# Reordering the group steps of the branch stage of a hybrid encoder layer

## The chip, the cores and the metric

The kernel runs on one core of one Trainium2 chip. The metric is the device time of one execution in microseconds (us). All times below come from executions of this program on the chip: three timed ones, and one profiled one whose trace is read here. The core has five engines that run side by side, each through its own instructions in order, and wait for one another by semaphores: TensorE (PE), VectorE (DVE), ScalarE (ACT), GpSimd (POOL) and SyncE (SP, which here only issues transfers).

## What is computed

One encoder layer over 2048 tokens of width 1024: a norm, one input projection, windowed attention on half of the width and a recurrent block on the other half, an output projection, and a mixture of experts. What matters here is the norm, the two branch products and the recurrent block:

```python
h = rmsnorm(x, ln1[l])
proj = h @ w_in[l]
xr = proj[..., c_v:c_x]
gr = proj[..., c_x:]
xc = centred_depthwise_conv(xr, conv_w[l], conv_b[l])
lru = bidirectional_rglru(xc, lru_wa[l], lru_ba[l], lru_wi[l], lru_bi[l], lru_lambda[l])
lru = (lru * jax.nn.gelu(gr.astype(jnp.float32))).astype(x.dtype)

# in bidirectional_rglru, for each direction
r, i = sigmoid(xb @ w_a + b_a), sigmoid(xb @ w_i + b_i)
log_a = -LRU_C * r * softplus(-lam)
a = exp(log_a)
u = sqrt(-expm1(2.0 * log_a)) * i * xc
h = scan(h = a * h + u)
```

## The kernel before

The layer is a sequence of stages; the change touches the first, `stage_branches`, and in it the loop over eight groups of 256 tokens. Tokens come in tiles of 128 (index `u`, two to a group), the branch width of 1024 columns in eight blocks of 128 (`jj` 0 to 3 make `xr`, 4 to 7 make the gelu's input), the recurrent width of 512 in four blocks (`j`, `LC = 4`). Each engine runs its own `step(g, ...)` for g = 0 to 7, written out in Python; the order of calls in it is the engine's order of work, and nothing else sets it. In step g four things are in hand: the products of group g (`proj`), the middle part of group m = g - 1 (`front`: gelu, convolution, gates, decays), the end of group k = g - 2 (`back`: root, input product, forward scan), and the norm of the two tiles of group g + 1 (`following`).

**TensorE** (lines 1287 to 1310, not touched): for each `jj` 24 matmuls of 128x128 by 256 columns (the product is made of three parts of split numbers), then, behind `jj` 1, eight transposes of tile 2g + 2 (`transpose_x`, L1258), behind `jj` 5 those of tile 2g + 3, and behind each of `jj` 4 to 7 the eight gate matmuls `gate_products(m, j)` (L1279). It waits in three places: at `jj` 0 for the split rows of group g (`h_ready`, written by VectorE's `low_h`); at `jj` 4 for the first gelu of group m, which frees the PSUM bank (`gelu_done`); and in `gate_products(m, j)` until the sigmoids of block j - 1 have read the two PSUM banks S_ps (`gates_f`, `gates_b`), and until the convolution of block j is there.

**ScalarE** in step g of the kernel before, in order: `square_x(2g+3)`, which waits for the transfer of that tile; `copy_xr(g, 0)` (L638, moves xr out of PSUM); `root(k)` (L652); `high_h(2g+2)` (L610, the rounded half of the transposed tile); `gelus(m)` (two, L646); `copy_xr(g, 1)`; `square_x(2g+4)` (L601), which waits for its tile; `gate(m, 0)`, `gate(m, 1)` (four sigmoids each, L662 and L664); `high_h(2g+3)`; `gate(m, 2)`, `gate(m, 3)`; the decays (four exp, four tanh, a square). Root, gelu, sigmoid and exp each have a load of a function table (ACT_TABLE_LOAD) ahead of them. `gate(m, 0)` overwrites what the end of group k still reads, so it waits for `u_ready`, which VectorE's `inputs(k)` sets:

```python
def gate(m, j):
    if m and j == 0:
        act.wait_ge(var_ready, m)
        act.wait_ge(u_ready, m)
```

**VectorE** in step g: `conv(m, 0)` (halo copy L945, then L957, L961), `inputs(k)` (L968, needs root), `mean_x(2g+3)` (L866), `low_h(2g+2)` (L877), `norm_x(2g+3)` (L871), `conv(m, 1)`, which needs `copy_xr(g, 1)`; in step 0 the chain of small operations `log_decays` (L898 to L912), whose first part needs an exp of ScalarE that stands behind `square_x(4)` there; `scan_forward(k)` (L984), `mean_x(2g+4)`, `low_h(2g+3)`, `norm_x(2g+4)`, then the products of the gates. GpSimd takes the -1/2 power between `mean_x` and `norm_x`.

**SyncE** issues the transfers of a step in order, each with its waits ahead of it: `store_h(2g+2)` (L389: two stores of 512 KB, waits for `h_ready`), `load_x(2g+4)` (L384: 512 KB, waits until the tile of two before has been transposed), the store of the gelus (L395), the store of the forward scan, `store_h(2g+3)`, `load_x(2g+5)`, and the two stores of the backward gates. Step 0 has `store_h(0)` and `store_h(1)` just ahead of it.

The names in the rows: `junk<-x_in` is square_x, `x_pad<-J_ps` copy_xr, `u_t<-u_t,tiny` root, `h_area<-T_ps` high_h on ACT and low_h on DVE, `gel<-J_ps` gelus, `r_f`, `xi_f`, `r_b`, `xi_b` the gates, `u_t<-u_t,xi_f` inputs.

Of the kernel before, what the change touches and what calls it, by code (L numbers as in the profile page):

```python
# [104 lines left out]
def stage_branches(nc, io, scr, keep, w_lo_tail, w_out_raw, w_out_in):  # L105
# [4 lines left out]
    with ctx:  # L110
# [3 lines left out]
        def sem(name):  # L114
            sems.append(nc.alloc_semaphore(name))
            return sems[-1]
# [151 lines left out]
        xi_ready = sem("xi_ready")  # L268
# [111 lines left out]
        def _(sp):  # L380
            def load_x(u):
                if u >= 2:
                    sp.wait_ge(xT_done, u - 1)
                sp.dma_start(x_in[:, u % 2, :], io["x"][u * P:(u + 1) * P, :]).then_inc(x_loaded[u % 2], 16)  # L384

            def store_h(u):
                sp.wait_ge(h_ready, u + 1)
                for n, name in enumerate(("h_hi", "h_lo")):
                    sp.dma_start(scr[name][u * P:(u + 1) * P, :],  # L389
                                 h_area[u // 2 % 2][:, n, u % 2, :].bitcast(F32)).then_inc(h_stored[u // 2 % 2], 16)  # L390
# [34 lines left out]
            def step(g, proj, front, back, following):  # L425
                if not proj:
                    return
                if g == NGRP - 1:
                    sp.wait_ge(branch_mm, 2 * LC * g)
                    sp.wait_ge(h_stored[0], 64 * NGRP // 2)  # L430
                    load_h(0, 0)
                    load_h(1, 1)
                if following:
                    store_h(2 * g + 2)
                    if 2 * g + 4 < NT:
                        load_x(2 * g + 4)
                if front:
                    sp.wait_ge(gelu_done, 2 * g)
                    store_group("gelu", gel[:, :, :], g - 1, gel_stored)
                if back:  # L440
                    sp.wait_ge(scanned, LC * (g - 1))
                    store_group("h_fwd", h_f[:, :, :], g - 2, hf_stored)
                if following:
                    store_h(2 * g + 3)
                    if 2 * g + 5 < NT:
                        load_x(2 * g + 5)
                if front:
                    sp.wait_ge(gates_b, 2 * LC * g)
                    store_group("r_back", r_b[:, :, :], g - 1, rb_stored)
                    sp.wait_ge(xi_ready, 2 * g)  # L450
                    store_group("xi_back", xi_b[:, :, :], g - 1, xib_stored)
# [144 lines left out]
        def _(act):  # L596
# [37 lines left out]
            def copy_xr(g, pair):  # L634
                act.wait_ge(branch_mm, 2 * LC * g + 2 * pair + 2)
                if g >= 2:
                    act.wait_ge(conv_done, LC * (g - 1))
                nc.scalar.copy(x_pad[:, g % 2, 2 * pair:2 * pair + 2, LEFT:LEFT + GRP],  # L638
                               J_ps[pair][:, :].rearrange("p (c n) -> p c n", n=GRP)).then_inc(xr_copied, 1)
# [10 lines left out]
            def root(n):  # L650
                wait(act, var_ready, n + 1)
                nc.scalar.activation(u_t[:, :, :], u_t[:, :, :], ACT.Sqrt, bias=tiny[:, 0:1]).then_inc(root_ready, 1)  # L652
# [5 lines that stand above are left out]
                    act.wait_ge(rb_stored, 16 * m)  # L658
                    act.wait_ge(xib_stored, 16 * m)
                for d, (r, i, done) in enumerate(((r_f, xi_f, gates_f), (r_b, xi_b, gates_b))):  # L660
                    act.wait_ge(gate_mm, 2 * (LC * m + j) + d + 1)
                    nc.scalar.activation(r[:, j, :], S_ps[d][:, 0:GRP], ACT.Sigmoid,  # L662
                                         bias=params[:, j, BA + d:BA + d + 1]).then_inc(done, 1)
                    nc.scalar.activation(i[:, j, :], S_ps[d][:, GRP:2 * GRP], ACT.Sigmoid,  # L664
                                         bias=params[:, j, BI + d:BI + d + 1]).then_inc(done, 1)
# [25 lines left out]
            def step(g, proj, front, back, following):  # L691
                m, k = g - 1, g - 2
                if not proj:
                    return
                if g == 0:
                    act.wait_ge(set_up, 6)
                if following:
                    square_x(2 * g + 3)
                copy_xr(g, 0)
                if back:  # L700
                    root(k)
                if following:
                    high_h(2 * g + 2)
                if front:
                    gelus(m)
                copy_xr(g, 1)
                if following and 2 * g + 4 < NT:
                    square_x(2 * g + 4)
                if g == 0:
                    act.wait_ge(soft_abs, 1)  # L710
                    nc.scalar.activation(soft[:, 1, :, :], soft[:, 0, :, :], ACT.Exp, scale=-1.0).then_inc(soft_exp, 1)
                if front:
                    gate(m, 0)
                    gate(m, 1)
                if following:
                    high_h(2 * g + 3)
                if g == 0:
                    for c in range(DC):
                        act.wait_ge(qkv_in[c], 16)
                        nc.scalar.activation(kv_hi[:, c, :], kv_raw[:, c, :], ACT.Copy,  # L720
                                             scale=ln1_col[:, c:c + 1]).then_inc(kv_hi_ready, 1)
                if front:
                    gate(m, 2)
                    gate(m, 3)
                    forward_decays(m)
# [137 lines left out]
        def _(dve):  # L863
# [101 lines left out]
            def inputs(n):  # L965

                wait(dve, root_ready, n + 1)
                nc.vector.tensor_tensor(u_t[:, :, :], u_t[:, :, :], xi_f[:, :, :], ALU.mult).then_inc(u_ready, 1)  # L968
# [7 lines left out]
            def scan_forward(k):  # L976
                dve.wait_ge(u_ready, k + 1)
                if k == 0:
                    dve.wait_ge(set_up, 6)
                if k:  # L980
                    dve.wait_ge(hf_stored, 16 * k)
                    dve.wait_ge(carried, k)
                for j in range(LC):
                    nc.vector.tensor_tensor_scan(h_f[:, j, :], a_t[:, j, :], u_t[:, j, :], carry_f[:, j:j + 1],  # L984
                                                 ALU.mult, ALU.add).then_inc(scanned, 1)
                dve.wait_ge(scanned, LC * (k + 1))
                nc.vector.tensor_copy(carry_f[:, :, None], h_f[:, :, GRP - 1:GRP]).then_inc(carried, 1)
# [8 lines left out]
            def step(g, proj, front, back, following):  # L996
                m, k = g - 1, g - 2
                par = g % 2
                if not proj:
                    return  # L1000
                if front:
                    conv(m, 0)
                if back:
                    dve.wait_ge(xi_ready, 2 * k + 2)
                    inputs(k)
                if following:
                    mean_x(2 * g + 3)
                    low_h(2 * g + 2)
                    norm_x(2 * g + 3)
                if front:  # L1010
                    conv(m, 1)
                if g == 0:
                    log_decays()
                if back:
                    scan_forward(k)
                if front:
                    nc.vector.tensor_copy(x_pad[:, par, :, 0:LEFT], x_pad[:, 1 - par, :, GRP:GRP + LEFT]).then_inc(halo, 1)
                    dve.wait_ge(halo, 3 * m + 3)
                if following:
                    if 2 * g + 4 < NT:  # L1020
                        mean_x(2 * g + 4)
                    low_h(2 * g + 3)
                    if 2 * g + 4 < NT:
                        norm_x(2 * g + 4)
                if g == 0:
                    for c in range(DC):
                        dve.wait_ge(kv_hi_ready, c + 1)
                        nc.vector.scalar_tensor_tensor(kv_lo[:, c, :], kv_raw[:, c, :], ln1_col[:, c:c + 1],
                                                       kv_hi[:, c, :], ALU.mult, ALU.subtract).then_inc(kv_ready, 1)
                if front:  # L1030
                    gated_inputs(m)
                    variance(m)
# [1450 lines left out]
```

## Time and profile before

| | us |
|---|---|
| median of three timed executions | 1918.94 |
| lowest and highest of them | 1917.8, 1922.18 |
| the profiled execution | 1913.18 |
| its span, first to last instruction | 1911.6 |
| the stretch from the first tile's products to the last gates of group 6 | 34.7 to 298 |

In the rows PE is TensorE's matmuls, DVE VectorE, ACT ScalarE, SPq the queue of SyncE. L638 is line 638 of the kernel before. In a timeline the columns are the start in us from the span's start, the duration in us (of all together where rows are merged, "x8"), engine, line, operation, out<-in, and in square brackets the time that the engine stood idle just before and what ended that idle time. The instructions of an engine overlap by up to 0.1 us, so that a start to the next start is a little less than a duration. PEclk is the clock granted to TensorE as a share of full speed (2.4 GHz); a value of 0.5 is 1.2 GHz.

### The profile page before, as it was taken

What the parts mean: (1) busy time and instruction counts of PE and PEld (TensorE: products, weight loads), DVE (VectorE), ACT (ScalarE), POOL (GpSimd) and SP (SyncE); (2) the same over time, 40 slices, a digit from 0 to 9 for tenths busy, and PEclk for the clock granted to TensorE, in tenths of its full rate; (3) what the DMA queues carried; (4) which work ended last, traced back from release to release, by engine and by line L of the source; (5) the groups of instructions that cost most, each with busy time, mean ns of one, the idle gap of its engine ahead of it and who ended that gap; (6) DMA issues with size and microseconds to landing.
All of it is one profiled execution on the core that took longest, in us unless ns stands there. A gap on an engine that the chain in (4) does not pass through costs nothing. (4 is left out here: it accounts for less than half of the span.)

```text
span 1911.6 us, 32343 instructions
## 1 busy us (share of the span) xinstructions
PE 1740.0 (91%) x10567; PEld 1518.1 (79%) x10568; DVE 1100.9 (58%) x1800; ACT 1068.1 (56%) x1704; POOL 371.2 (19%) x448
## 2 busy tenths in 40 slices
PE   6988997799999996999926999999999999999997
PEld 5888896588888875888825888888888888888886
DVE  4454454566666673333543866888857567564551
ACT  3565675756666562111122866888857666565561
POOL 1000001122222222000072222222222222222221
PEclk9999998899999997999967999999999999999998
DMA  8333434643333316655555987999987879677651
GB/s 296 137 133 144 155 154 100 220 133 133 130 127 128 108 56 202 218 200 184 176 155 177 333 284 253 357 367 364 369 269 261 277 253 325 204 241 231 191 182 28
DMA packets 172584, 394.48 MB, mean 206 GB/s; under 512 B 17961, under 2 KB 44033, under 8 KB 172513
## 3 DMA queue, kind: packets, MB, share of 16 engines
q1 hardware_dynamic: 155448, 350.81, 52.1%
q0 software_dynamic: 16960, 42.92, 9.1%
q8 instruction: 33, 0.54, 0.1%
q14 instruction: 23, 0.18, 0.0%
q10 hardware_dynamic: 120, 0.03, 0.0%
HBM read 309.49 MB, written 93.90 MB: 211 GB/s over the span
## 5 line engine op out<-in xcount | busy, mean ns | idle before, releaser
L2259 DVE TENSOR_TENSOR ring_w_lo<-ring_raw,ring_w_hi 128x1024 fp32r<-128x1024 f32 x380 | 444.6, 1218 | 120.8 <-ACT ring_w_hi L2209 120.8
L2209 ACT CAST ring_w_hi<-ring_raw 128x1024 fp32r<-128x1024 f32 x372 | 370.7, 1047 | 0.0
L2327 PE MATMUL moe_U_ps<-ring_w_hi,moe_x_hi 128*128 128x256 f32 x752 | 215.0, 286 | 0.0
L2331 PE MATMUL moe_U_ps<-ring_w_hi,moe_x_lo 128*128 128x256 f32 x752 | 211.6, 281 | 0.0
L2330 PE MATMUL moe_U_ps<-ring_w_lo,moe_x_hi 128*128 128x256 f32 x752 | 211.1, 281 | 0.0
L1300 PE MATMUL J_ps<-h_area,w_hi 128*128 128x256 f32 x512 | 154.3, 301 | 10.8 <-ACT gel L646 6.0
L818 ACT ACTIVATE att_buf<-att_buf,neg_max 128x384 f32<-128x384 f32 (+1 forms) x128 | 77.0, 602 | 138.0 <-DVE neg_max L1190 137.6
L2327 PE MATMUL moe_Y_ps<-ring_w_hi,moe_h_hi 128*128 128x512 f32 x376 | 151.8, 404 | 0.0
L2327 PE MATMUL moe_G_ps<-ring_w_hi,moe_x_hi 128*128 128x512 f32 x376 | 149.5, 398 | 2.5 <-DVE moe_x_lo L2264 2.5
L2331 PE MATMUL moe_Y_ps<-ring_w_hi,moe_h_lo 128*128 128x512 f32 x376 | 149.3, 397 | 0.0
L2330 PE MATMUL moe_G_ps<-ring_w_lo,moe_x_hi 128*128 128x512 f32 x376 | 149.2, 397 | 0.0
L2331 PE MATMUL moe_G_ps<-ring_w_hi,moe_x_lo 128*128 128x512 f32 x376 | 149.2, 397 | 0.0
L2330 PE MATMUL moe_Y_ps<-ring_w_lo,moe_h_hi 128*128 128x512 f32 x376 | 148.7, 396 | 0.0
L1301 PE MATMUL J_ps<-h_area,w_hi 128*128 128x256 f32 x512 | 146.0, 285 | 0.0
L2330 PEld LDWEIGHTS moe_U_ps<-ring_w_lo,moe_x_hi 128*128 128x128 f32 x752 | 141.6, 188 | 2.3
L2327 PEld LDWEIGHTS moe_U_ps<-ring_w_hi,moe_x_hi 128*128 128x128 f32 x752 | 141.5, 188 | 2.0
L2331 PEld LDWEIGHTS moe_U_ps<-ring_w_hi,moe_x_lo 128*128 128x128 f32 x752 | 141.5, 188 | 0.0
L2218 ACT CAST moe_h_hi<-moe_H_ps 128x256 fp32r<-128x256 f32 x94 | 35.0, 373 | 182.6 <-PE moe_H_ps L2349 182.6
L1190 DVE CUSTOM_DVE_ANT_0 att_buf<-S_ps,bias,neg_sink 128x384 f32<-128x384 f32 (+1 forms) x128 | 76.7, 600 | 92.1 <-PE S_ps L1429 89.6
L1429 PE MATMUL S_ps<-kT,qT 128*128 (+2 forms) x256 | 108.9, 508 | 16.9 <-DVE neg_max L1190 8.0
L2149 POOL DMA_INDIRECT out<-moe_y_row,moe_add_row x49 | 80.4, 1641 | 219.4 <-ACT moe_y_row L2242 213.7
L1300 PEld LDWEIGHTS J_ps<-h_area,w_hi 128*128 128x128 f32 x512 | 99.0, 193 | 16.8 <-ACT gel L646 7.4
(312 smaller groups left out, 4057.8 us busy)
## 6 DMA issues: line engine op xcount, KB each, us to landing
ring_raw<-in_w_gate SPq DMA_DIRECT2D x64, 1024.0 KB, 7.3
ring_raw<-in_w_up SPq DMA_DIRECT2D x64, 1024.0 KB, 6.6
ring_raw<-in_w_down SPq DMA_DIRECT2D x64, 1024.0 KB, 9.0
x_in<-in_x SPq DMA_DIRECT2D x16, 512.0 KB, 5.2
s_h_hi<-h_area SPq DMA_DIRECT2D x16, 512.0 KB, 2.7
s_h_lo<-h_area SPq DMA_DIRECT2D x16, 512.0 KB, 4.0
h_area<-s_h_hi SPq DMA_DIRECT2D x16, 512.0 KB, 4.7
h_area<-s_h_lo SPq DMA_DIRECT2D x16, 512.0 KB, 5.5
```

The source lines that it names most:

```text
L818: nc.scalar.activation(p_buf[i % 4][:, c0:c1], p_buf[i % 4][:, c0:c1], ACT.Exp, bias=neg_max[par][:, i:i + 1], scale=-1.0, accum_out=exp_s ...
L1190: nc.vector.tensor_tensor_reduce(out=p_buf[i % 4][:, c0:c1], in0=S_ps[i % 2][:, c0:c1], in1=bias[:, i, c0:c1], scale=1.0, scalar=neg_sink[ ...
L1300: nc.tensor.matmul(branch_ps[jj], w_hi[:, c, cols], hi, start=c == 0, stop=False)
L1301: nc.tensor.matmul(branch_ps[jj], w_hi[:, c, cols], lo, start=False, stop=False)
L1429: nc.tensor.matmul(S_ps[i % 2][:, c0:c1], qT[par][:, i, :], kT[:, bass.ds(k0 + c0, c1 - c0)], start=True, stop=True).then_inc(scores_done, 1)
L2149: nc.gpsimd.indirect_dma_start(out=out, out_offset=bass.IndirectOffsetOnAxis(ap=add_row[1][:, 2:3], axis=0), in_=y_row[:, :], in_offset=No ...
L2209: nc.scalar.copy(w_hi[:, n, :], raw[:, n, :]).then_inc(w_hi_ready, 1)
L2218: nc.scalar.copy(h_hi[:, 2 * half:2 * half + 2, :], H_ps[half]).then_inc(h_hi_ready, 1)
L2259: nc.vector.tensor_tensor(w_lo[:, n, :], raw[:, n, :], w_hi[:, n, :], ALU.subtract).then_inc(w_ready, 1)
L2327: leading = nc.tensor.matmul(out, hi, w_hi[:, slot, cols], start=first, stop=False)
L2330: nc.tensor.matmul(out, hi, w_lo[:, slot, cols], start=False, stop=False)
L2331: return nc.tensor.matmul(out, lo, w_hi[:, slot, cols], start=False, stop=last)
```

## The change

Nothing is added or removed; calls are moved in the steps of three engines. On SyncE each `load_x` is put ahead of the `store_h` that stood before it. On ScalarE `root(k)` is moved behind the gelus and `copy_xr(g, 1)`, and `gate(m, 0)` ahead of `square_x(2g+4)`. On VectorE `inputs(k)`, with its wait, is moved behind `low_h`, `norm_x` and `conv(m, 1)`, just ahead of the scan that uses it.

```diff
@@ sync @@
                 if following:
-                    store_h(2 * g + 2)
                     if 2 * g + 4 < NT:
                         load_x(2 * g + 4)
+                    store_h(2 * g + 2)
...
                 if following:
-                    store_h(2 * g + 3)
                     if 2 * g + 5 < NT:
                         load_x(2 * g + 5)
+                    store_h(2 * g + 3)
@@ scalar @@
                 copy_xr(g, 0)
-                if back:
-                    root(k)
                 if following:
                     high_h(2 * g + 2)
                 if front:
                     gelus(m)
                 copy_xr(g, 1)
+                if back:
+                    root(k)
+                if front:
+                    gate(m, 0)
                 if following and 2 * g + 4 < NT:
                     square_x(2 * g + 4)
...
                 if front:
-                    gate(m, 0)
                     gate(m, 1)
@@ vector @@
                 if front:
                     conv(m, 0)
-                if back:
-                    dve.wait_ge(xi_ready, 2 * k + 2)
-                    inputs(k)
                 if following:
                     mean_x(2 * g + 3)
                     low_h(2 * g + 2)
...
                 if back:
+                    dve.wait_ge(xi_ready, 2 * k + 2)
+                    inputs(k)
                     scan_forward(k)
```

ScalarE's order in step 2, from the first copy out of PSUM to the next tile's square, in the kernel before (u_t is what root takes, gel the gelus, r_f to xi_b the first gates, junk the square):

```order
L638 COPY x_pad<-J_ps0 128x2x256
L652 ACT_TABLE_LOAD
L652 ACTIVATE u_t<-u_t,tiny 128x1024
L610 CAST h_area1<-T_ps 128x1024
L646 ACT_TABLE_LOAD
L646 ACTIVATE gel<-J_ps2 128x512
L646 ACTIVATE gel<-J_ps3 128x512
L638 COPY x_pad<-J_ps1 128x2x256
L601 ACTIVATE junk,x_sum<-x_in 128x1024
L662 ACT_TABLE_LOAD
L662 ACTIVATE r_f<-S_ps0,par_cols 128x256
```

and the same place in the changed kernel:

```order
L638 COPY x_pad<-J_ps0 128x2x256
L610 CAST h_area1<-T_ps 128x1024
L646 ACT_TABLE_LOAD
L646 ACTIVATE gel<-J_ps2 128x512
L646 ACTIVATE gel<-J_ps3 128x512
L638 COPY x_pad<-J_ps1 128x2x256
L652 ACT_TABLE_LOAD
L652 ACTIVATE u_t<-u_t,tiny 128x1024
L662 ACT_TABLE_LOAD
L662 ACTIVATE r_f<-S_ps0,par_cols 128x256
L664 ACTIVATE xi_f<-S_ps0,par_cols 128x256
L662 ACTIVATE r_b<-S_ps1,par_cols 128x256
```

A table load and the root have gone from between the first copy and the gelus to behind the second copy, and the first four sigmoids with their load stand ahead of the square. The number of table loads in a step is four in both.

VectorE's order in the same step, from the end of the first convolution to the scan, in the kernel before (u_t from xi_f is the input product):

```order
L961 SCALAR_TENSOR_TENSOR xc<-x_pad,par_cols,xc 128x256 x6
L968 TENSOR_TENSOR u_t<-u_t,xi_f 128x1024
L866 TENSOR_SCALAR x_scale<-x_sum 128x1
L877 TENSOR_TENSOR h_area1<-T_ps,h_area1 128x1024
L871 TENSOR_SCALAR x_in<-x_in,x_scale 128x1024
L945 COPY x_pad<-x_pad 128x2
L957 TENSOR_SCALAR xc<-x_pad,par_cols 128x256 x2
L961 SCALAR_TENSOR_TENSOR xc<-x_pad,par_cols,xc 128x256 x6
L984 SCALAR_TENSOR_TENSOR h_f<-a_t,carry_f,u_t 128x256 x4
```

and in the changed kernel, whose lines are numbered one higher there:

```order
L962 SCALAR_TENSOR_TENSOR xc<-x_pad,par_cols,xc 128x256 x6
L867 TENSOR_SCALAR x_scale<-x_sum 128x1
L878 TENSOR_TENSOR h_area1<-T_ps,h_area1 128x1024
L872 TENSOR_SCALAR x_in<-x_in,x_scale 128x1024
L946 COPY x_pad<-x_pad 128x2
L958 TENSOR_SCALAR xc<-x_pad,par_cols 128x256 x2
L962 SCALAR_TENSOR_TENSOR xc<-x_pad,par_cols,xc 128x256 x6
L969 TENSOR_TENSOR u_t<-u_t,xi_f 128x1024
L985 SCALAR_TENSOR_TENSOR h_f<-a_t,carry_f,u_t 128x256 x4
```

The input product stands behind the second convolution, so the rest of the chain in between moves forward by one product, and `u_ready` is set later.

## Rows read from the trace of the kernel before

**Rows 1.** The page, busy time, share of the span and instructions of each engine.
```profile
PE 1740.0 (91%) x10567; PEld 1518.1 (79%) x10568; DVE 1100.9 (58%) x1800; ACT 1068.1 (56%) x1704; POOL 371.2 (19%) x448
```

**Rows 2.** Waits of PE from 34 to 300 us: total us, times, longest.
```profile
PE S_ps L1279 <- ACT xi_f L664: 11.6, 5, 3.8
PE J_ps L1300 <- ACT gel L646: 6.0, 5, 1.2
PE J_ps L1300 <- DVE h_area L877: 2.8, 1, 2.8
```

**Rows 3.** Busy us by stretch, steps 2 and 3: length, busy by engine, PEclk, DMA.
```profile
95.53:131.20 35.67, 31.88 (x242) 30.64 (x241) 17.95 (x34) 23.28 (x41) 1.10 (x2) 1.00 0.40 148
131.20:171.00 39.80, 34.77 (x242) 33.02 (x241) 17.94 (x34) 23.28 (x41) 1.10 (x2) 0.91 0.36 133
```

**Rows 4.** Timeline of PE in step 3.
```profile
139.13 0.38 PE L1300 MATMUL J_ps<-h_area,w_hi 128*128 128x256 f32 x1 [1.19 <-ACT gel L646]
...
142.07 1.89 PE L1279 MATMUL S_ps<-xc,gates 128*128 128x256 f32 x8
146.63 1.04 PE L1258 MATMUL T_ps<-ident,x_in 128*128 128x128 f32 x8
151.50 3.75 PE L1279 MATMUL S_ps<-xc,gates 128*128 128x256 f32 x8 [3.83 <-ACT xi_f L664]
```

**Rows 5.** Timeline of ACT in step 3.
```profile
133.24 0.57 ACT L638 COPY x_pad<-J_ps 128x512 f32<-128x512 f32 x1
133.82 1.28 ACT L652 ACT_TABLE_LOAD   x1
135.11 1.16 ACT L652 ACTIVATE u_t<-u_t,tiny 128x1024 f32<-128x1024 f32 x1
136.17 1.00 ACT L610 CAST h_area<-T_ps 128x1024 fp32r<-128x1024 f32 x1
137.19 1.28 ACT L646 ACT_TABLE_LOAD   x1
138.48 1.08 ACT L646 ACTIVATE gel<-J_ps 128x512 f32<-128x512 f32 x2
...
148.06 1.06 ACT L601 ACTIVATE junk<-x_in 128x1024 bf16<-128x1024 f32 x1 [8.02 <-DMA x_in<-in_x]
...
150.52 0.47 ACT L662 ACTIVATE r_f<-S_ps,par_cols 128x256 f32<-128x256 f32 x1
```

**Rows 6.** Timeline of DVE in step 3.
```profile
133.83 0.17 DVE L945 COPY x_pad<-x_pad 128x2 f32<-128x2 f32 x1 [0.28 <-ACT x_pad L638]
...
137.07 1.21 DVE L968 TENSOR_TENSOR u_t<-u_t,xi_f 128x1024 f32<-128x1024 f32 x1
138.20 0.14 DVE L866 TENSOR_SCALAR x_scale<-x_sum 128x1 f32<-128x1 f32 x1
...
140.08 0.17 DVE L945 COPY x_pad<-x_pad 128x2 f32<-128x2 f32 x1
...
143.31 2.67 DVE L984 TENSOR_TENSOR_SCAN h_f<-a_t,carry_f,u_t 128x256 f32<-128x256 f32 x4
```

**Rows 7.** Timeline of SP's queue in step 3: the load of x.
```profile
140.36 0.79 SPq L384 DMA_DIRECT2D x_in<-in_x  x1
```

**Rows 8.** Timeline of SP's queue, ACT, DVE and PE, end of step 0.
```profile
43.05 1.23 SPq L384 DMA_DIRECT2D x_in<-in_x  x1
49.30 1.06 ACT L601 ACTIVATE junk<-x_in 128x1024 bf16<-128x1024 f32 x1 [6.88 <-DMA x_in<-in_x]
50.59 0.17 DVE L900 TENSOR_SCALAR soft<-soft 128x8 f32<-128x8 f32 x1 [11.42 <-ACT soft L711]
...
55.57 1.21 DVE L877 TENSOR_TENSOR h_area<-T_ps,h_area 128x1024 fp32r<-128x1024 f32 x1
56.84 0.39 PE L1300 MATMUL J_ps<-h_area,w_hi 128*128 128x256 f32 x1 [2.78 <-DVE h_area L877]
```

**Rows 9.** Busy us by stretch, in step 0; the last two are DMA share and GB/s.
```profile
40.00:48.00 8.00, 8.00 (x71) 8.00 (x70) 0.00 (x0) 0.59 (x1) 0.00 (x0) 1.00 1.01 377
```

## The prediction

> **What bounds the kernel now.** I read the page first: TensorE's matmuls are busy for 91% of the span [rows 1], so what can be gained is time in which PE stands still or runs slowly. The change lies in the branch stage, so the next view is the list of PE's waits there [rows 2]. It has three entries, all at the head of a group of matmuls: 11.6 us in five waits at the gates for sigmoids of ScalarE, 6.0 us in five waits at `jj` 4 for the first gelu, and one wait of 2.8 us for `low_h`. The third view is the busy time of two whole steps [rows 3]. Step 2 is 35.67 us long with 31.88 us of PE at full clock. Step 3 is 39.80 us long with 34.77 us of PE and a granted clock of 0.91: the same 192 products, 16 transposes and 32 gate matmuls took 2.9 us more. The fourth are the timelines of one step, to see who is late and why.
>
> In step 3, PE comes to `jj` 4 and idles 1.19 us for the gelu, and comes to the second gates at 147.67 (151.50 less 3.83) and idles 3.83 us [rows 4]; the eight matmuls behind that wait took 3.75 us where the eight ahead of it took 1.89, which is the lower of the two clock levels. On ScalarE [rows 5] the gelu is late because a table load and the root, 133.82 to 136.17, stand ahead of `high_h`, a second load and the gelus. The gates are late because `square_x` idles 8.02 us for its tile, and table load and sigmoids are queued behind it. The tile is late because its transfer was issued at 140.36 [rows 7] behind `store_h`, though the transposes that free its buffer began at 131.20 (the start of the second stretch of rows 3) and take about 1 us [rows 4].
>
> **The change part by part.** I work with step 3 as the pattern and take the wait of 1.19 us out, so `jj` 4 starts at 137.94, the first gates of the group at 140.88, the second at 146.48 [rows 4].
>
> *Root behind the gelus.* ScalarE's path to the first gelu loses the load and the root, 136.17 - 133.82 = 2.35 us [rows 5]. `high_h` then runs 133.82 to 134.84, the load to 136.13, and the first gelu ends near 136.7 (138.48 less 2.35, plus half of the 1.08 us of the pair). PE needs it at 137.94, so 1.2 us are left over and the wait is gone: 6.0 us over five steps [rows 2]. Next late there would be the end of jj 3 itself, PE's own work.
>
> *First gates ahead of the square, root and input product ahead of the gates.* This adds a wait: `gate(m, 0)` needs `u_ready`, which is now set at the end of a longer chain. ScalarE: `copy_xr(g, 1)` can start when PE has finished `jj` 3, at about 138.0, and ends 0.57 us later, at 138.6; table load 1.28 and root 1.16 end at 141.0 [rows 5]. VectorE: the first convolution ends at 137.07 as before; the input product of 1.13 us (137.07 to 138.20) is no longer there, so the second convolution starts at 140.08 - 1.13 = 138.95 in place of 140.08 (the copy of 138.6 is in time), takes 143.31 - 140.08 = 3.23, and ends at 142.18; the root is there since 141.0; the input product ends at 143.4 [rows 6]. The scan then starts at 143.31, as before, so nothing behind it moves. ScalarE: load of the sigmoid table 143.4 to 144.7 (in the order of the changed kernel it stands between root and sigmoid, and I take it to be held by the same wait), two sigmoids of 0.47 us [rows 5] to 145.6, four to about 146.3. PE needs the first pair at 146.48: 0.9 us are left over. The first gate products are done at 140.88 + 1.9 and are not what it waits for. Behind the wait on ScalarE stand `square_x(2g+4)`, `gate(m, 1)`, `high_h(2g+3)`. The square takes till 147.5, when PE is just at the end of half of the second gate products, so `gate(m, 1)` goes on at once and PE's third, 4.56 us behind the second (as 142.07 to 146.63) [rows 4], finds S_ps read. So the waits at the gates go, 11.6 us [rows 2].
>
> *The clock.* Step 2, idle for 3.8 us in all (35.67 less 31.88), has a granted clock of 1.00; step 3's is 0.91, and its slow matmuls stand behind the wait of 3.83 us [rows 3, 4]. I saw no other slow stretch in steps 1 to 6. With that wait gone the 2.9 us are not lost either.
>
> *x transfers ahead of h stores.* `load_x(2g+4)` waits for the transposes of tile 2g + 2, `store_h(2g+2)` for their subtraction on VectorE, which comes later, so the load never holds the store up except by its issue of 0.8 us [rows 7]. Issued near 132.6, with the 7.7 us that it took before (140.36 to 148.06) [rows 5, 7], the tile is there at 140.3, 6 us ahead of the square. In steps 1 to 6 this covers the same wait as the move of `gate(m, 0)` does: either would do, so it counts once. It counts alone in step 0 [rows 8]. There the load was issued at 43.05, behind three pairs of stores; the square started at 49.30, ScalarE's exp and VectorE's chain of small operations (from 50.59) followed, `low_h` came at 55.57, and PE waited 2.78 us. In the changed kernel two stores of 512 KB less are ahead of it; at 377 GB/s [rows 9] each takes 1.4 us, so all of that chain comes 2.8 us sooner. The wait is all but gone: I take 2.7 us. From below it is 1.2 us, were only the issue of one store to count; from above 2.8.
>
> *Step 7.* It has no transposes, so PE comes to the second gates about 0.9 us (eight transposes) sooner against the chain worked out above. The 0.9 us left over are used up; cost 0 to 0.2 us, I take 0.1.
>
> *The sum.* 6.0 + 11.6 + 2.9 + 2.7 - 0.1 = 23.1 us. The profiled execution of 1913.18 us becomes 1890.1, its span 1888.5. The timed executions lie 4.6 to 9 us above the profiled one; I have no row that says where, and take the gain over as it is: 1918.94 - 23.1 = 1895.8, say 1896. What follows the branch stage starts sooner by the same amount, and its waits run from its own start, as the code issues all of its loads behind the last products.
>
> *A rule against it.* The loads of the sigmoid and the gelu table are the part of the new chain that nothing covers. Each load shown took 1.28 us, and the operation behind it started 1.29 us after the load did (133.82 to 135.11, 137.19 to 138.48) [rows 5]: the sum takes that. The Trainium skill, "ScalarE: Activation LUTs", section "What ACT_TABLE_LOAD costs", puts a switch at 1283 ns and 1380 ns more for a drain, 2.66 us in all. By the page the sigmoids would come 1.38 us later, 0.5 us of it beyond what is left over, and the result would be near that of rival 2. The trace agrees with the first part of this rule and not with the second: no idle time stands ahead of a load or behind it.
>
> **The rivals.**
>
> 1. *The time left over at the first gates is not there.* All of the new chain must fit: copy, convolution, input product, load, sigmoids. For it speaks that 0.9 us is less than one VectorE operation of 1.2 us [rows 6]; against it, that all its terms are durations that repeat in each step. One such operation more in the way costs 0.3 us a step, two 1.5; six steps at 1.0 us give 6: 1902.
>
> 2. *A switch of tables costs more where a function has just run.* In the new order four switches still stand in a step, but three are in a row (gelu, root, sigmoid). At twice the row, 1.28 us more for each: the gelu's load uses up the 1.2 us and 0.1 beyond, the sigmoids' load the 0.9 and 0.4 beyond, 0.5 us in five steps, and in step 7 the whole 1.3: 3.8 us, 1899.6. Against it: the row of the gelu's load, which already stands directly behind an operation [rows 5].
>
> 3. *The hand-over gives some back.* Behind the stage PE has long waits, and stretches at the lower clock fall where they will. One stretch like step 3's costs 2.9 us [rows 3]; one or two more of them give 1899 to 1902. Against: the order of work there does not change.
>
> 4. *The transfer in step 0 does not come sooner*, since transfers that are in flight together share the engines. Then the 2.7 us stay: 1898.5, within the range.
>
> 5. *Slower.* `u_ready` now ties ScalarE to VectorE in the middle of a step, and S_ps and PE hang on it: each us of delay beyond 0.9 is a us of PE, in six steps. The point from which this decides is (23.1 / 6) + 0.9 = 4.8 us: were `inputs(k)` that much later than 143.4, about the length of the convolution and the root together, the gain would be used up; at 6 us later the kernel takes 1926. It would need the convolution to wait for the root, which the code does not ask for.
>
> 6. *The change does not do what it says*: `gate(m, 0)` is moved, but held by a wait that the trace of before hides behind the tile's, and stays where it was (150.52 in step 3 [rows 5]). Then only gelu and step 0 are won, 8.7 us: 1910.
>
> **How the numbers follow.** Forecast 0.74, rival 1 0.08, rival 2 0.03, rival 3 0.05, rival 4 0.03, rival 5 0.05 (0.02 of it a delay that only uses the gain up, within 0.2%), rival 6 0.02. A measurement of this kernel can tell about 0.2%, 4 us, from no change. Faster by more than that: 0.94 (0.95 less 0.01 of rival 3); within it 0.03; slower 0.03. The forecast's own spread comes from the waits for tiles: step 3's was 3.83 us with 2.9 of clock, the other four 7.8 together; were the timed executions, which are longer, to have two more like step 3's, the gain is 29 us, 1890. At the upper end rivals 1 to 4 reach 1902, and 2 us more are for the spread of the timed executions, which was 4.4 us. Range 1889 to 1904.
>
> **What would show it.** Steps of 31.9 us each from group 1 to 6; no PE wait for gelus, for sigmoids or for `low_h` between 34 and 280; a granted clock of 1.0 all through; ScalarE idle before the sigmoid's table load with VectorE's input product as what ended it; the square of tile 2g + 4 with no wait for its transfer; the gates of group 5 ending some 23 us sooner. A PE wait at the gates in step 7 alone is the 0.1 us. If PE waits at the second gates in every step, rival 1 or 2 has come; a pause behind each table load would tell rival 2. If the stage is 23 us shorter and the total is not, it is rival 3.

## The result and the profile after

| | before | changed |
|---|---|---|
| median of four timed executions, us | 1918.49 | 1889.49 |
| lowest and highest | 1917.8, 1922.18 | 1888.08, 1892.13 |
| profiled execution's span | 1911.6 | 1886.6 |
| first products of the attention stage (end of the branch stage) | 298.01 | 272.92 |
| from there to the end of the span | 1613.5 | 1613.7 |

The ratio is 0.9846, with a 95% interval of 0.983 to 0.9862: 29 us faster, where 23 were forecast. The time, 1889.49 us where 1896 was forecast, lies at the lower edge of the range that was given (1889 to 1904): two of the four executions are below 1889, and the ratio times 1918.49 is 1888.9. Two differences are to be explained: between the two profiled executions the gain is 25.0 us, not 23.1, and between the medians of the timed ones it is 4 us more again. In the profiles all of it lies in the branch stage; behind it the two traces are equally long.

The waits of PE from 34 to 300 us in the changed kernel (engine, tile and line, what it waited for, total us, times, longest):

```profile
PE S_ps L1279 <- DVE xc L962: 8.0, 1, 8.0
PE S_ps L1279 <- ACT xi_f L664: 2.9, 1, 2.9
PE J_ps L1300 <- DVE h_area L878: 1.0, 1, 1.0
PE J_ps L1387 <- DVE qkv_lo L1085: 0.4, 1, 0.4
```

Against [rows 2] the five waits for gelus and the five for sigmoids are gone, and `low_h` of step 0 is down from 2.8 to 1.0 us. The other three entries stand behind the last group. The kernel before had them too, and they came into this window because the stage is shorter. Its waits from 34 to 360 us hold them beside those of [rows 2] (the six for sigmoids are the five of 11.6 us and one more):

```profile
PE S_ps L1279 <- ACT xi_f L664: 14.6, 6, 3.8
PE S_ps L1279 <- DVE xc L961: 8.0, 1, 8.0
...
PE J_ps L1387 <- DVE qkv_lo L1085: 0.4, 1, 0.4
```

Steps 2 and 3 by stretch, columns as in [rows 3]:

```profile
91.90:123.30 31.40, 31.40 (x243) 30.57 (x242) 18.01 (x34) 23.12 (x41) 1.10 (x2) 1.00 0.44 168
123.30:154.69 31.39, 31.39 (x243) 30.56 (x241) 18.00 (x34) 23.12 (x41) 1.10 (x2) 1.00 0.44 168
```

A step is as long as its PE work, at full clock. But that work is 31.4 us, not the 31.88 that step 2 of before shows [rows 3]: there the busy time held, beside the matmuls, what each restart behind a wait costs (0.48 us for the two waits of that step). Step 3 on ScalarE:

```profile
125.33 0.57 ACT L638 COPY x_pad<-J_ps 128x512 f32<-128x512 f32 x1
125.80 1.01 ACT L610 CAST h_area<-T_ps 128x1024 fp32r<-128x1024 f32 x1
126.82 1.28 ACT L646 ACT_TABLE_LOAD   x1
128.12 1.09 ACT L646 ACTIVATE gel<-J_ps 128x512 f32<-128x512 f32 x2
130.07 0.59 ACT L638 COPY x_pad<-J_ps 128x512 f32<-128x512 f32 x1 [0.87 <-PE J_ps L1302]
...
131.98 1.15 ACT L652 ACTIVATE u_t<-u_t,tiny 128x1024 f32<-128x1024 f32 x1
135.53 1.28 ACT L662 ACT_TABLE_LOAD   x1 [2.40 <-DVE u_t L969]
136.82 0.47 ACT L662 ACTIVATE r_f<-S_ps,par_cols 128x256 f32<-128x256 f32 x1
137.20 0.47 ACT L664 ACTIVATE xi_f<-S_ps,par_cols 128x256 f32<-128x256 f32 x1
...
138.27 1.07 ACT L601 ACTIVATE junk<-x_in 128x1024 bf16<-128x1024 f32 x1
```

and the same step on VectorE and on PE (the eight transposes, then the second gates):

```profile
131.02 0.16 DVE L946 COPY x_pad<-x_pad 128x2 f32<-128x2 f32 x1
...
134.25 1.22 DVE L969 TENSOR_TENSOR u_t<-u_t,xi_f 128x1024 f32<-128x1024 f32 x1
135.50 2.68 DVE L985 TENSOR_TENSOR_SCAN h_f<-a_t,carry_f,u_t 128x256 f32<-128x256 f32 x4
```

```profile
137.28 1.04 PE L1258 MATMUL T_ps<-ident,x_in 128*128 128x128 f32 x8
138.16 1.89 PE L1279 MATMUL S_ps<-xc,gates 128*128 128x256 f32 x8
```

The chain is the one that was foreseen: second copy, convolution (131.02), input product (134.25), and only then the sigmoids' table load, with VectorE's product as what ended ScalarE's 2.40 us of idle time. The first pair of sigmoids ends at 137.67, and PE comes at 138.16: 0.5 us are left over. The square at 138.27 waits for nothing where it waited 8.02 us [rows 5]. The sigmoids' table load takes 1.28 us, and the first sigmoid starts 1.29 us after the load did. (By the Trainium skill, "ScalarE: Activation LUTs", section "What ACT_TABLE_LOAD costs", a drain of 1380 ns comes on top of the load; no such time shows here, so the trace does not agree with that part.)

The end of step 0, on SP's queue, ScalarE, VectorE and PE, answers to [rows 8]:

```profile
40.68 1.08 SPq L384 DMA_DIRECT2D x_in<-in_x  x1
...
47.16 1.06 ACT L601 ACTIVATE junk<-x_in 128x1024 bf16<-128x1024 f32 x1 [5.10 <-DMA x_in<-in_x]
...
48.44 0.17 DVE L901 TENSOR_SCALAR soft<-soft 128x8 f32<-128x8 f32 x1 [9.64 <-ACT soft L713]
...
53.44 1.22 DVE L878 TENSOR_TENSOR h_area<-T_ps,h_area 128x1024 fp32r<-128x1024 f32 x1
```

The load was issued 2.37 us sooner, but from its issue to the square that waited for it went 6.5 us in place of 6.2, with the two stores behind it in flight too. The chain came 2.1 us sooner. PE had started step 0 0.4 us sooner as well, so its wait is shorter by 1.8 us and not by 2.1.

### The profile page after: what moved, and what is told of

It is laid out like the page before. It is cut to its first block and busy times, and to the rows that moved or that the text cites. A ratio compares the mean times of both kernels' runs of the same rounds, so it can differ in the third digit from the quotient of the medians.

```text
span 1886.6 us, 32343 instructions
## 1 busy us (share of the span) xinstructions
PE 1734.4 (92%) x10567; PEld 1515.1 (80%) x10568; DVE 1100.9 (58%) x1800; ACT 1068.3 (57%) x1704; POOL 369.3 (20%) x448
## 5 line engine op out<-in xcount | busy, mean ns | idle before, releaser
L2242 ACT ACTIVATE moe_y_row<-moe_Y_ps,moe_add_row 128x1024 f32<-128x1024 f32 x47 | 52.6, 1119 | 92.8 <-PE moe_Y_ps L2331 92.8
```

The lines of the kernel that those rows point to most:

```text
L2242: nc.scalar.activation(y_row[:, :], Y_ps[:, :], ACT.Copy, scale=add_row[1][:, 1:2].bitcast(F32)).then_inc(y_ready, 1)
```

## The experiments

Each ratio is to the kernel before as it was timed beside the run: its median was 1919.57 us beside e0 to e3, 1919.69 beside f0 and e4 to e6, and 1917.8 beside e7 to e9. In the diffs only the edit against the named kernel is shown, and "..." marks lines left out. "End of stage" is the start of the first products of the attention stage in the profile, 298.01 before and 272.92 in the changed kernel.

| kernel | median us | ratio to before, 95% interval | end of stage | rest of the span |
|---|---|---|---|---|
| e0, before again | 1920.64 | 1.0002 (0.999 to 1.0014) | 299.26 | 1617.1 |
| f0, changed again | 1889.86 | 0.9856 (0.9836 to 0.9876) | 273.10 | 1614.7 |
| e1, x first alone | 1900.75 | 0.9887 (0.9869 to 0.9906) | 281.66 | 1618.5 |
| e2, all but x first | 1892.95 | 0.9866 (0.9847 to 0.9886) | 276.53 | 1615.5 |
| e3, root and input product alone | 1909.34 | 0.9949 (0.9934 to 0.9965) | 289.01 | 1616.0 |
| e4, square before the gates | 1888.71 | 0.9844 (0.9828 to 0.9861) | 273.13 | 1613.0 |
| e5, input product 0.4 later | 1893.3 | 0.9863 (0.9846 to 0.9881) | 276.02 | 1615.8 |
| e6, input product 1.6 later | 1896.19 | 0.9887 (0.987 to 0.9904) | 281.46 | 1612.7 |
| e7, exp ahead | 1888.11 | 0.984 (0.9817 to 0.9863) | 272.12 | 1618.8 |
| e8, convolution ahead | 1890.18 | 0.9851 (0.9828 to 0.9874) | 272.70 | 1615.9 |
| e9, both | 1886.01 | 0.9826 (0.9804 to 0.9848) | 271.07 | 1614.6 |

### Both kernels again: where are the other 4 us?

> The kernel before, unchanged, with a second profile and the granted clock of each timed execution. Open is why the gain was 29 us between the timed executions and 25 us between the two profiled ones. Theory A: in most executions of the kernel before the tile transfers come later than in the one profiled (1913.2 us), so that its waits at the gates, and slow-clock stretches behind them, are longer: a new profile near 1918 us ends the branch stage at 301 to 304 us in place of 298.0, and the rest is 1613.6 us long again. Theory B: the 5 us are somewhere behind the branch stage: it ends at 298.0 again and the rest is 1618 us long. Ratio to before 1.000.

> The changed kernel, unchanged, with the granted clock of each timed execution. Theory A: the timed executions of the kernel before lie above its profiled one because each of its waits can be followed by a stretch at the lower clock level, which varies from one execution to the next; with the waits gone, the changed kernel has such stretches only behind the stage, so its executions spread less within the stage, its profile shows a clock of 1.0 from 34.7 us to the end of the stage near 273 us again, and the mean granted clock is near 0.968 in most executions where that of the kernel before is 0.963 to 0.967. 1889.5. Theory B: chance between programs, and the clock differs no more than in the kernel before.

The kernel before took 1914.48 to 1923.62 us in the twelve executions of e0, around a median of 1920.64. With those that ran beside all the experiments there are 47 of it, and none is as short as the profiled execution on which the prediction was built, 1913.18 (the shortest took 1913.75). The span of that one was 1911.6 us and its mean granted clock 0.968. Mean granted clocks of single executions, with their times (of e0 five of the twelve):

```
kernel before (e0):   1914.48 0.967   1917.96 0.966   1920.48 0.965   1922.67 0.964   1923.62 0.962
changed kernel:       1888.08 0.969   1888.25 0.969   1890.74 0.968   1892.13 0.968
changed kernel (f0):  1889.41 0.968   1889.49 0.968   1890.23 0.968   1895.23 0.965
```

The time goes with the clock: over 38 timed executions of the kernel before (e0's, and those beside e0 to e6 and f0) a line through the two has 1.55 us for each 0.001. Their mean clock is 0.9652, so 0.0028 under the profiled one, which makes 4.4 us by that line. (With all 47 the line has 1.72 us for each 0.001, and it makes 4.9.) The changed kernel has 0.9685 in its first four executions, as in its profile, and 0.9672 in f0, where three of four have the 0.968 that theory A wanted.

The profile of e0 shows where some of that slow clock lies. A short stretch behind step 0's wait and steps 2, 3 and 5 of it, columns as in [rows 3]:

```profile
57.30:60.70 3.40, 3.40 (x18) 3.40 (x17) 3.08 (x8) 0.00 (x0) 0.00 (x0) 0.50 0.98 347
...
97.07:133.18 36.11, 31.91 (x242) 30.67 (x241) 17.95 (x34) 23.30 (x41) 1.10 (x2) 1.00 0.40 146
133.18:170.20 37.02, 33.53 (x242) 31.98 (x241) 17.95 (x34) 23.30 (x41) 1.10 (x2) 0.95 0.39 143
...
205.26:242.19 36.93, 33.57 (x243) 31.92 (x241) 17.96 (x34) 23.31 (x41) 1.10 (x2) 0.95 0.40 143
```

Two steps have a clock of 0.95 and 1.6 to 1.7 us more of PE work each, and a third stretch at the lower level lies behind step 0's wait. In all that is 10.2 us at the lower level, where the first profile had 6.8, all of it in step 3. In both profiles of the changed kernel the clock is 1.00 from 35 us to the end of the stage. What stands behind the stage varies too, in every kernel: in the 13 profiles it is between 1612.7 and 1618.8 us long, and which kernel it is makes no difference that I can see.

So theory A is only half borne out. That waits are followed now and then by a stretch at the lower level, that this differs between executions of one program, and that the changed kernel has none in the stage, is in the profiles. But theory A wanted e0's stage to end at 301 to 304 us with 1613.6 behind it. It ended at 299.26 with 1617.1 behind it: of the 4.8 us by which the profiled execution of e0 (1917.96) is longer than the first (1913.18), 1.3 lie in the stage and 3.6 behind it, which is nearer to theory B. With a rest of 1615.4 us, the mean of the 13, and 1.6 us around the span, a time of 1919.8 (the median of the 38) would leave 302.8 us for the stage of before, and 1889.9 (the median of eight) leaves 272.9 for the changed one, where its profiles have 272.92 and 273.10. The 302.8 is worked out and not seen: the two profiles of before have 298.01 and 299.26. That the other 4 us are slow clock behind the removed waits is therefore likely, and not shown.

### Which part removes which wait

> Only the x transfers go ahead of the h stores; ScalarE and VectorE keep the order of before. My theory: the tile is there when ScalarE wants it, so the square follows the second copy at once, and the gates' waits (11.6 us, and 2.9 us of slow clock) and 1.8 us of step 0 go; the gelu's 6.0 us in five waits stay. With 0.26 us for each of five waits that vanish: 17.6 us less, 1901, or down to 1897 if the 4 us more of the timed executions lie in these waits. Rival: the gates' move is what removes these waits, and then this kernel gains only step 0's 1.8 us: 1917.

e1 is the kernel before with the SyncE part of the diff alone. Its waits of PE from 34 to 300 us:

```profile
PE S_ps L1279 <- DVE xc L961: 8.0, 1, 8.0
PE J_ps L1300 <- ACT gel L646: 6.0, 5, 1.2
PE J_ps L1300 <- DVE h_area L877: 1.9, 1, 1.9
```

All five waits for sigmoids are gone by this part alone, and the gelu's 6.0 us stay. 1900.75 is what was expected, and the rival (1917) falls. Steps 2 to 6 start 32.9 us apart: 31.4 of work, 1.2 of idle time and 0.26 beside it.

> The changed kernel with the h stores ahead of the x transfers again. My theory: PE's second gates wait for nothing, since the first sigmoids stand ahead of the square; step 0's wait is 2.8 us again in place of 1.0, and the square, late by its tile, can push the second block's sigmoids to within 0.3 us of PE's third gates. 1891.5 if that fits in every step, up to 1896 where a tile lands late. Rival: the transfers' order is what removed the gates' waits: 1905 and more, with waits of 2 us at the gates.

e2 is the changed kernel with this taken back:

```diff
                 if following:
+                    store_h(2 * g + 2)
                     if 2 * g + 4 < NT:
                         load_x(2 * g + 4)
-                    store_h(2 * g + 2)
```

(and the same for tile 2g + 5). Ahead of the last group it has one wait:

```profile
PE J_ps L1300 <- DVE h_area L878: 3.4, 1, 3.4
```

Steps 1 to 6 are 31.4 us long: the order of the gates removes their waits without the transfers too. The 3.6 us that the stage is longer are step 0's wait, 3.4 in place of 1.0, and a stretch of slow clock behind it.

> The changed kernel with the first gates back behind the square of the next tile (x transfers still first). My theory: with the tile there in time the square fits into ScalarE's wait of 2.4 us for the input product, the gates start at the same moment, and nothing changes: 1889.5, no wait at the gates. Rival: the gates' place matters by itself, and PE waits for sigmoids about 1 us a step: 1896.

```diff
-                if front:
-                    gate(m, 0)
                 if following and 2 * g + 4 < NT:
                     square_x(2 * g + 4)
 ...
                 if front:
+                    gate(m, 0)
                     gate(m, 1)
```

1888.71: the same as the changed kernel. In step 3 of its profile the square fits in ahead of the wait:

```profile
133.24 1.04 ACT L601 ACTIVATE junk<-x_in 128x1024 bf16<-128x1024 f32 x1
134.19 0.18 ACT L601 ACTIVATION_READ_ACCUMULATOR junk<-x_in 128x1 f32 x1
135.74 1.28 ACT L662 ACT_TABLE_LOAD   x1 [1.36 <-issue]
```

With the stage 0.2 us later than in the changed kernel, the load starts where it did. The two parts of the change cover the same waits at the gates, and either alone is enough, as the prediction counted them.

> Of the change only root behind the gelus and the second copy, and the input product behind the second convolution; the h stores and the square stand where they stood before. My theory: the gelu's five waits of 1.2 us and their 0.26 us go, 7.3 us; the gates' waits stay, for the tile's transfer comes about as much sooner as PE does: 1911. Rival: PE only reaches the late gates sooner and waits for them the longer, and the time is that of before, 1918.

e3 is the changed kernel with both taken back, so that only root and input product are moved. Its waits:

```profile
PE S_ps L1278 <- ACT xi_f L664: 11.4, 5, 3.1
PE J_ps L1299 <- DVE h_area L877: 2.6, 1, 2.6
```

The gelu's waits are gone, and the gates' are 11.4 us in place of 11.6: PE does not simply wait for the gates the longer. 1909.34, 10.2 us below the kernel before as timed beside it (1919.57), where 7.3 had been expected; the stage is 9.0 us shorter in the profile. For the 1.7 us more in the profile slow clock is the likely cause, not a shown one: e3's profile has one stretch of it in the stage, of 3.4 us, and the first profile of before one of 6.8. The time of e3 and that of e1 (18.8 us below before) make 29.1 us, the gain of the whole change.

### What a wait costs beyond its idle time

> The changed kernel with one more VectorE operation of 0.4 us (its result is overwritten) ahead of the input product, so the first gates start 0.4 to 0.5 us later in steps 2 to 7. By the trace of the changed kernel 0.5 us are left over at PE's second gates in steps 2 to 6 and about 0.2 in step 7, so at most one short wait: 1889.5 to 1890.5. If the chain had no time left over, six waits of 0.4 us and their restarts would give 1893.5.

> The same with four such operations, 1.6 to 1.7 us later. Left over are 0.5 us, so PE waits at the second gates 1.1 to 1.2 us in steps 2 to 6 and about 1.4 in step 7. If a wait costs just its idle time: 7.2 us, 1896.7. My theory from the sum of the step lengths is that each costs about 0.26 us more (matmuls that restart): 8.7 us, 1898.2, and more where a stretch of slow clock follows.

```diff
+        delayed = sem("delayed")
...
                 if back:
+                    if k:
+                        dve.wait_ge(hf_stored, 16 * k)
+                        dve.wait_ge(carried, k)
+                    for j in range(4):
+                        nc.vector.scalar_tensor_tensor(h_f[:, j, :], xc[:, 0, :], 1.0, xc[:, 1, :],
+                                                       ALU.mult, ALU.add).then_inc(delayed, 1)
+                    dve.wait_ge(conv_done, LC * (m + 1))
+                    dve.wait_ge(delayed, 4 * (k + 1))
                     dve.wait_ge(xi_ready, 2 * k + 2)
                     inputs(k)
```

(`range(1)` and `1 *` in e5.) The waits of e6 at the gates, and its step 2 by stretch:

```profile
PE S_ps L1288 <- ACT xi_f L665: 6.6, 6, 1.6
```

```profile
92.00:124.60 32.60, 31.59 (x242) 30.55 (x241) 19.44 (x38) 23.04 (x42) 1.10 (x2) 1.00 0.42 162
```

Five waits of 1.0 us, and 1.6 in step 7. Steps 2 to 6 start 32.63 us apart, 1.24 more than in the changed kernel, for 1.01 us of idle time: a wait costs 0.23 us besides. The stage is 8.4 us longer than f0's, near the 8.7 that the theory with restarts gave. The median is 6.3 us above f0's, which is less than either forecast (7.2 and 8.7); the rest of the span, 1612.7 us, is the shortest of all profiles. None of the waits of 1.0 and 1.6 us is followed by slow clock.

e5 went otherwise than expected. No wait is listed in steps 2 to 6, but the steps are 31.63 us apart, 0.24 more. Here are the transposes and the second gates of step 3, in e5 and then in e6:

```profile
138.94 1.04 PE L1267 MATMUL T_ps<-ident,x_in 128*128 128x128 f32 x8
139.98 1.97 PE L1288 MATMUL S_ps<-xc,gates 128*128 128x256 f32 x8
```

```profile
139.34 1.04 PE L1267 MATMUL T_ps<-ident,x_in 128*128 128x128 f32 x8
141.39 1.97 PE L1288 MATMUL S_ps<-xc,gates 128*128 128x256 f32 x8 [1.01 <-ACT xi_f L665]
```

In the changed kernel the gates start 0.88 us behind the start of the transposes and take 1.89 us. In e5 they start 1.04 us behind, just when the transposes have ended, and take 1.97. The chain just reached PE: the overlap of 0.16 us with the matmuls ahead is lost, and the group takes 0.08 us longer, which makes the 0.24. In e6 the same two stand beside the idle time. Step 7 of e5 waited 0.6 us. That is 2 us in all, and the median is 3.4 us above f0's. Step 0's wait is 1.8 us in e5's profile, and a slow stretch follows it; what the other 1.4 us are is open.

### A version that goes further

> The changed kernel, with the small exp of step 0 ahead of the square of tile 4 in place of behind it, so VectorE's chain of small operations no longer hangs on that tile's transfer. What is left of step 0's wait (0.8 to 1.8 us in the profiles so far) should go, with 0.23 us of restart and any slow clock behind it: 1887 to 1889. If the wait stays, it is the high part of tile 3, not the chain, that is late: 1889.5.

```diff
                 copy_xr(g, 1)
+                if g == 0:
+                    act.wait_ge(soft_abs, 1)
+                    nc.scalar.activation(soft[:, 1, :, :], soft[:, 0, :, :], ACT.Exp, scale=-1.0).then_inc(soft_exp, 1)
 ...
-                if g == 0:
-                    act.wait_ge(soft_abs, 1)
-                    nc.scalar.activation(soft[:, 1, :, :], soft[:, 0, :, :], ACT.Exp, scale=-1.0).then_inc(soft_exp, 1)
```

Step 0's wait is gone from the list, whose first entries for the stretch of 34 to 360 us are

```profile
PE S_ps L1429 <- DVE neg_max L1190: 9.6, 1, 9.6
PE S_ps L1279 <- DVE xc L962: 8.0, 1, 8.0
PE S_ps L1279 <- ACT xi_f L664: 3.6, 1, 3.6
```

and the end of the stage is 0.8 us sooner. The median of 1888.11, as expected, is 1.4 us below the changed kernel's first one and 1.8 below f0's, and the intervals overlap: the two cannot be told apart.

> The changed kernel, with both convolutions of the last group ahead of the last variance product of the loop, which waits 4.1 us for ScalarE. PE stood idle 8.0 us for that convolution at the end of the stage. My theory: it stands 2.5 to 3 us, the matmuls behind it come 5 us sooner, and of the slow-clock stretch behind the wait some goes: 1882 to 1886. Rival: the next wait, for ScalarE's sigmoids of the last group (2.9 to 3.7 us) or the rounded parts of the q weights, takes all of it: 1889.

```diff
                 if front:
                     gated_inputs(m)
-                    variance(m)
+                    if following:
+                        variance(m)

             branch_schedule(step)
+            conv(NGRP - 1, 0)
+            conv(NGRP - 1, 1)
+            variance(NGRP - 2)
 ...
             last = NGRP - 1
-            conv(last, 0)
-            conv(last, 1)
```

```profile
PE S_ps L1431 <- DVE neg_max L1192: 9.6, 1, 9.6
PE S_ps L1281 <- ACT xi_f L664: 3.7, 1, 3.7
...
PE S_ps L1281 <- DVE xc L962: 2.5, 1, 2.5
PE J_ps L1389 <- DVE qkv_lo L1087: 1.9, 1, 1.9
```

The wait of 8.0 us is 2.5, as expected. Of the 5.5 us gained 1.5 come back at the products with the q weights (L1389, where the changed kernel waits 0.4 us) and 0.8 at the sigmoids, and the attention scores behind them (the wait of 9.6 us) start at 326.92 in place of 331.36, 4.4 us sooner. The time is not shorter: 1890.18 where 1882 to 1886 was expected. The rest of the span behind these scores is 1561.6 us in place of 1555.3, and in it the clock records show three stretches of 3.4 us at the lower level, and one longer by as much, that the first profile of the changed kernel has not; f0, whose kernel is the changed one, has two of the same. The five executions of e8 have mean clocks of 0.965 to 0.968. Whether the edit itself brings the slow clock on, or chance did, these runs don't settle. e9, with both edits, had the lowest median of all.

> Both of these edits: the gains add up, as they lie 230 us apart: 1880 to 1885.

1886.01 (1884.15 to 1887.27), 31.8 us below the kernel before as timed beside it, and 1 us above the 1880 to 1885 that were expected: the 5 us that e8 was to bring did not come. Its interval overlaps that of the changed kernel, so it is likely, not shown, that it is the faster.

## Why the prediction was right or wrong

**Root behind the gelus: right.** All five waits are gone, no new one stands there, and the copy behind the gelus waits for PE (0.87 us), as PE's own work had been named as the next.

**Gates, root and input product: right in the mechanism, the time left over was 0.5 us and not 0.9.** The distance from `jj` 4 to the second gates, 8.54 us, was read in a step where PE had just stopped, and held a restart; in the changed kernel it is 8.28. The other 0.1 us are in the chain. e5 shows that the 0.5 us are real: with 0.5 us more in the chain (an operation of 0.42 us and its hand-over) PE was just reached. In step 7 no wait showed, so the 0.1 us were not paid. Rival 1 would have begun at 0.5 us of delay and not at 0.9.

**The clock: right as far as the profiled execution goes.** For the others it is the likely seat of the miss of the whole (below).

**x transfers: right for steps 1 to 6** (they cover the same wait as the gates' move, e1, e2 and e4), **mis-sized in step 0**: 2.7 us were taken, and 1.8 came (2.78 to 1.01). I took the load as issued sooner by two stores' time at the full rate, 2.8 us. It was issued 2.4 us sooner and took 0.2 us longer with two stores in flight behind it, as rival 4 had it in part, and PE came to the wait 0.4 us sooner. In seven profiles of kernels with x first and the exp in its old place the wait is between 0.8 and 1.9 us.

**The sum: 23.1 us, and 25.0 between the profiles.** Missing from it is what a wait costs beyond its idle time: 0.23 us, measured in e6, in ten waits, 2.3 us. It stood in the rows: [rows 3] gave step 2 31.88 us of PE work, and I took that as what the step would be ("Steps of 31.9 us"), where it is 31.4. The excess of step 3 was counted against the same 31.88. With 0.9 us less from step 0, the 0.1 us of step 7 not paid, and a start of the stage 0.4 us sooner, the sum comes to 25.0.

**From the profiled execution to the median: the step that failed.** The prediction said of the 4.6 to 9 us between the two that no row showed where they were, and took the gain over as it is: 1918.94 - 23.1. The runs showed 25.0 us between the profiled executions and 29 to 30 between the medians, in both timings of the changed kernel. So of the 6.3 us by which 1895.8 is above 1889.5, 1.9 are the sum's and 4.4 are this step's. What stands beside them is the clock: the timed executions of the kernel before have a mean clock 0.0028 under its profiled one, worth 4.4 us by their own line, and those of the changed kernel are within 0.0013 of its own. An execution that is shorter than all of the timed ones was a hint that it had fewer losses than most, of the kind that the change removes. The text had a mechanism for the low end ("two more like step 3's, the gain is 29 us, 1890") and the median came out there. No profile shows those two stretches: e0's has one more in the stage than the first, and 3.6 of its 4.8 us lie behind the stage. Where in an execution the 4 us are stays open.

The rivals: 1 and 5 rest on the chain being late, and it was not, until e5 and e6 made it so; e6 shows their price, 1.24 us a step for 1 us of wait, where the prediction had 1. Rival 2 would have needed a second load's time, and the load took one. Rival 3 did not come: behind the stage the time was 1613.5 and 1613.7 us. Rival 6 did not come: the sigmoids' table load started when the input product was done.

## What to carry to other kernels

Where the profiled execution is shorter than every timed one, a gain read from it can be too small if the change removes waits, as it was here: compare the mean granted clock of each execution before the sum is carried over. Price a removed wait at its idle time and the restart behind it (here 0.23 to 0.26 us), and take the length of the undisturbed step from a step that has no wait, not from the busy time of one that has. Two edits against one wait count once, but the second may be what keeps it away when the first fails; what shows it is to undo each alone, as e1, e2 and e4 do.

## What was not expected of the hardware

A wait is not followed by a slow clock by its length alone. In e0 PE's wait of 3.0 us in step 2 was followed by none, and the one of 2.3 us in step 3 was. In e3 the one of 3.1 us in step 3 was followed by none, and the one of 2.5 us in step 2 was. Step 0's wait of 2.8 us in the first profile was followed by none, that of 1.8 us in e5 was. The same program takes 1914 to 1924 us, and its mean clock (0.968 to 0.962) goes with that. And a pause of PE that is too short to be listed still cost 0.24 us a step (e5).
